# Norm order and two-pass start of the first attention layer's feed-forward in a two-block kernel

## The edit

VectorE's `modulate` goes over all eight latent tiles first and over the context tiles then, with the low part two operations behind; each product has its own count in `xr_ready`. ACT's `split_shifted` follows that order. The high parts of units 2 and 3 move ahead of `split_shifted`; the two copies of the condition stand together behind it, and the Silu table's load behind both. TensorE multiplies the first two pairs (units 0 to 3) in a new function, `columns_apart`: a pass over the latent columns in the order of units 0, 2, 1, 3, then a pass over the context columns in the order 0 to 3, in matmuls of 256 columns; a unit counts as done in the second pass. The loop over the other pairs starts at 1. Layer 1 has latents only at this place, and its order stays. In the places where `xr_ready` is waited for later, the counts go up by 8.

```diff
             def split_shifted(count0, l, shift, n):
-                for k in range(KT):
-                    act.wait_ge(S("xr_ready"), count0 + k + 1)
-                    for c in range(n // SEQ):
+                for c in range(n // SEQ):
+                    for k in range(KT):
+                        act.wait_ge(S("xr_ready"), count0 + KT * c + k + 1)
                         t = slice(c * SEQ, c * SEQ + SEQ)
                         nc.scalar.activation(xh[:, k, t], y[:, k, t], ACT.Identity,
...
                 stream_summed(PH[f"wo{l}"], f"f{l}", n, h)
-                split_shifted((4 + 3 * l) * KT, l, 3, n)
+                if l == 0:
+                    for half in range(2):
+                        u_ = 2 * (PH["gu0"].step0 + 1) + half
+                        high(u_, u_ // SLOTS + 1, u_ % SLOTS)
+                split_shifted((4 + 4 * l) * KT, l, 3, n)
                 if l == 0:
                     for half in range(2):
                         condition_to(csb_late, (half,))
-                        if half:
-                            preload(ACT.Silu)
-                        u_ = 2 * (PH["gu0"].step0 + 1) + half
-                        high(u_, u_ // SLOTS + 1, u_ % SLOTS)
+                    preload(ACT.Silu)
                 gate_up(PH[f"gu{l}"], n, FT * (l + 1))
...
+            def columns_apart(ph, ready):
+                for c, units in enumerate(((0, 2, 1, 3), (0, 1, 2, 3))):
+                    cols = slice(c * SEQ, c * SEQ + SEQ)
+                    for u_ in units:
+                        pair, half = u_ // 2, u_ % 2
+                        if c == 0:
+                            if half == 0:
+                                banks_ready(ph, 0, pair)
+                            unit_ready(ph, 0, pair, half)
+                        slot = (2 * ph.step0 + u_) % SLOTS
+                        for o in range(2):
+                            for kk in range(HALF):
+                                k = HALF * half + kk
+                                if o == 0 and pair == 0:
+                                    pe.wait_ge(S("xl_ready"), ready + c * KT + k + 1)
+                                mm = three(ps[:, 2 * pair + o, cols], wh[:, slot, kk, o * P:o * P + P], wl[:, slot, kk, o * P:o * P + P],
+                                           xh[:, k, cols], xl[:, k, cols], c == 0 and k == 0, k == KT - 1)
+                        if c:
+                            mm.then_inc(units_done, 1)
...
-                features(PH[f"gu{l}"], n, fresh=("xl_ready", XL_COUNT[f"f{l}"] - n // SEQ * KT, n // SEQ))
+                if l == 0:
+                    columns_apart(PH["gu0"], XL_COUNT["f0"] - 2 * KT)
+                features(PH[f"gu{l}"], n, fresh=("xl_ready", XL_COUNT[f"f{l}"] - n // SEQ * KT, n // SEQ), behind=1 - l)
...
             def modulate(l, w, n):
-                parts = [slice(c * SEQ, c * SEQ + SEQ) for c in range(n // SEQ)]
-                def scaled(k):
-                    for c, t in enumerate(parts):
-                        ins = V.scalar_tensor_tensor(y[:, k, t], h[:, k, t], gsc[:, l, w, k, c:c + 1], rstd_ps[:, t],
-                                                     ALU.mult, ALU.mult)
-                    ins.then_inc(S("xr_ready"), 1)
-                def low(k):
-                    for c, t in enumerate(parts):
+                order = [(k, c, slice(c * SEQ, c * SEQ + SEQ)) for c in range(n // SEQ) for k in range(KT)]
+                for at_ in range(len(order) + 2):
+                    if at_ < len(order):
+                        k, c, t = order[at_]
+                        V.scalar_tensor_tensor(y[:, k, t], h[:, k, t], gsc[:, l, w, k, c:c + 1], rstd_ps[:, t],
+                                               ALU.mult, ALU.mult).then_inc(S("xr_ready"), 1)
+                    if at_ >= 2:
+                        k, c, t = order[at_ - 2]
                         xh_count[0] += 1
                         dve.wait_ge(S("xh_ready"), xh_count[0])
                         V.scalar_tensor_tensor(xl[:, k, t], y[:, k, t], mod[:, l, section(l, 3 * w) + k, c:c + 1],
                                                xh[:, k, t].bitcast(F32), ALU.add, ALU.subtract).then_inc(S("xl_ready"), 1)
-                lagged(scaled, low, 2)
```

More of the change, by code:

```diff
@@ L993, in _ @@
                     norm("m0", h, SEQ, 2 * KT)
-                split_part((3 + 2 * l) * KT, l, 0, range(KT), y[:, :, 0:SEQ])
+                split_part((3 + 3 * l) * KT, l, 0, range(KT), y[:, :, 0:SEQ])
                 if l == 0:
@@ L1001, in _ @@
                     for k in range(KT):
-                        split_part(6 * KT, 1, 1, (k,), y[:, :, SEQ:NT])
+                        split_part(7 * KT, 1, 1, (k,), y[:, :, SEQ:NT])
                         if k in (2, 3):
@@ L1151, in joined, with features @@
                                         skip_group_check=True)
-            def features(ph, n, a=xh, b=xl, ktiles=KT, fresh=None, wide=False, within=None, first=0):
+            def features(ph, n, a=xh, b=xl, ktiles=KT, fresh=None, wide=False, within=None, first=0, behind=0):
                 def body(i):
@@ L1180, in features @@
                     body(1)
+                elif behind:
+                    with pe.Fori(behind, ph.iters) as i:
+                        body(i)
                 else:
                     run(pe, ph, body, ph.iters - 1 if within else 0)
+            def columns_apart(ph, ready):
[17 more added lines that the diff above has]
+                            mm.then_inc(units_done, 1)
             def tokens(ph, tiles, within):
```

## The program it belongs to

```python
h  = h  + g_m  * y
hc = hc + cg_m * yc
...
h  = h  + g_f  * swiglu(modulate(rmsnorm_2(h,  norm_ffn[i]), sh_f,  sc_f),  gate_up[i], down[i])
hc = hc + cg_f * swiglu(modulate(rmsnorm_2(hc, norm_ffn[i]), csh_f, csc_f), gate_up[i], down[i])
```

## The kernel as it stood

| | before |
|---|---|
| median of 3 runs | 1428.61 us (1426.51 to 1429.37) |
| profiled execution: span from first to last instruction | 1427.6 us |
| TensorE busy | 1388.2 us, 97% of the span |
| VectorE, ACT, GpSimd busy | 53%, 43%, 60% |
| granted TensorE clock, mean | 0.988 |

### Its profile

One profiled execution on the slowest core, in us unless ns is written; L12 is line 12 of the kernel. 1 busy time (PEld: TensorE's weight loads), 2 busy tenths in 40 slices (PEclk: granted clock), 3 DMA queues, 4 the chain that ended last, 5 costly groups with the idle time before them and its releaser, 6 DMA issues.

```text
span 1427.6 us, 24789 instructions
## 1 busy us (share of the span) xinstructions
PE 1388.2 (97%) x8721; PEld 1224.3 (86%) x8721; DVE 750.8 (53%) x1354; ACT 619.3 (43%) x1001; POOL 851.4 (60%) x424
## 2 busy tenths in 40 slices
PE   9999999999999998899999999999999999999998
PEld 8999999999788886787888888888888788888897
DVE  5986557665534556627556655432514483444411
ACT  6476444445524444624333223222332365555542
POOL 6867887897375476232544443544465443588895
PEclk9999999999899999999999999999999999999999
DMA  7744778894222222023655556553393101455563
GB/s 280 257 130 163 260 280 322 284 316 137 72 89 75 83 65 75 31 89 117 212 184 194 190 193 220 176 178 132 98 238 97 44 28 61 134 191 178 190 207 103
DMA packets 83148, 227.28 MB, mean 159 GB/s; under 512 B 23824, under 2 KB 29200, under 8 KB 82832
## 3 DMA queue, kind: packets, MB, share of 16 engines
q1 hardware_dynamic: 82640, 224.91, 47.0%
q10 hardware_dynamic: 448, 1.57, 0.5%
HBM read 222.26 MB, written 1.05 MB: 156 GB/s over the span
## 4 chain that ended last, share of the span: by engine, by line
PE 43%; issue 32%; POOL 22%; DVE 1%; ACT 1%; DMA 1%; POOLq 0%; SPq 0%; DVEq 0%; ACTq 0%
POOL wl L569 19%; PE ps L1143 8%; PE ps L1145 8%; PE ps L1144 8%; PE ps L1149 6%; PE ps L1150 3%; PE ps L1230 1%; PE ps L1220 1%; PE ps L1221 1%; PE ps L1222 1%; PE ps L1586 1%; PE ps L1244 1%; PE ps L1512 1%; POOL xhl L589 1%; PE ps L1533 1%
## 5 line engine op out<-in xcount | busy, mean ns | idle before, releaser
L569 POOL TENSOR_TENSOR wl<-raw,wh 128x1024 fp32r<-128x1024 f32 x310 | 747.6, 2432 | 503.3 <-ACT wh L679 503.0
L1143 PE MATMUL ps<-xhl,wh 128*128 128x256 f32 (+1 forms) x1312 | 442.8, 338 | 7.8 <-POOL wl L569 2.5
L679 ACT ACTIVATE wh<-raw 128x1024 fp32r<-128x1024 f32 x310 | 321.0, 1055 | 279.2 <-PE ps L1145 200.2
L1145 PE MATMUL ps<-xhl,wl 128*128 128x256 f32 (+1 forms) x1312 | 436.7, 333 | 0.0
L1144 PE MATMUL ps<-xhl,wh 128*128 128x256 f32 (+1 forms) x1312 | 436.7, 333 | 0.0
L1143 PEld LDWEIGHTS ps<-xhl,wh 128*128 128x128 f32 x1312 | 250.2, 191 | 41.1 <-POOL wl L569 5.7
L1145 PEld LDWEIGHTS ps<-xhl,wl 128*128 128x128 f32 x1312 | 250.0, 191 | 24.1
L1144 PEld LDWEIGHTS ps<-xhl,wh 128*128 128x128 f32 x1312 | 250.3, 191 | 22.6
L1143 PE MATMUL ps<-fh,wh 128*128 128x256 f32 (+1 forms) x528 | 168.7, 320 | 0.6 <-POOL wl L569 0.6
L1145 PE MATMUL ps<-fh,wl 128*128 128x256 f32 (+1 forms) x528 | 169.2, 320 | 0.0
L1144 PE MATMUL ps<-fl,wh 128*128 128x256 f32 (+1 forms) x528 | 169.0, 320 | 0.0
(11 more groups left out here) (248 smaller groups left out, 1953.9 us busy)
## 6 DMA issues: line engine op xcount, KB each, us to landing
raw<-wall SPq DMA_DIRECT2D x310, 512.0 KB, 3.5
ada_late<-wada SPq DMA_DIRECT2D x56, 512.0 KB, 3.3
ada<-wada SPq DMA_DIRECT2D x40, 512.0 KB, 5.0
bias<-rpb SPq DMA_DIRECT2D x16, 256.0 KB, 6.1
h<-xin SPq DMA_DIRECT2D x4, 512.0 KB, 5.1
sww<-qk SPq DMA_DIRECT2D x16, 128.0 KB, 2.4
csb<-cond SPq DMA_DIRECT2D x1, 1024.0 KB, 5.6
sw<-u ACTq DMA_DIRECT2D x2, 512.0 KB, 6.4
```

The lines of the kernel that those rows point to most:

```text
L569: nc.gpsimd.tensor_tensor(wl[:, slot, :, :], raw[:, slot, :, :], wh[:, slot, :, :].bitcast(F32), ALU.subtract).then_inc(lo_ready, 1)
L679: nc.scalar.activation(wh[:, slot, :, :], raw[:, slot, :, :], ACT.Copy).then_inc(hi_ready, 1)
L1143: nc.tensor.matmul(o, wa, xa, start=start, stop=False, skip_group_check=True)
L1145: return nc.tensor.matmul(o, wb, xa, start=False, stop=stop, skip_group_check=True)
```

## Expected

TensorE, 97% busy, was taken as the bound, with weights timed by VectorE's last low half. That half 2.54 us late starts the fourth pair at 683.85 against 681.50: 1428.6 + 2.4 = 1431.0 us, range 1428.4 to 1432.9.

## On the chip

Run time stayed within half a per cent, up by 0.2%.

The changed kernel takes 1430.75 us (median of 20 runs, 1428.32 to 1435.68) against 1427.69 us before (median of 20 runs, 1425.51 to 1431.07). The ratio is 1.002, with a 95% interval of 1.0013 to 1.0028: some 3 us slower, at the edge of what I had called no change.

A forecast was written before the change was run, and what follows sets the result against it.

The forecast's parts named there:

- The hold: VectorE's first low halves are blocked while GpSimd subtracts for units 2 and 3; all later VectorE operations come 2.54 us later.
- The feed: Low weights of units 4 and 6, timed by VectorE's last low half; third pair 0.8 us to spare, fourth 0.3.
- TensorE's own sum: First two gate/up pairs: 0.4 us of wait won, 1.3 lost to narrower matmuls, so 0.9 us later.
- steps of 0.120 us: Each 256-column matmul in the two passes: 192 take 23.04 us against 21.76 for 96 of 512 columns.
- No collision: Rival, chance 0.15: VectorE and GpSimd miss each other; fourth pair starts at 681.3 instead of 681.5; -0.2 us, 1428.4.
- Hold without a late feed: Rival, chance 0.07: VectorE is held but loads or conditions come earlier; only TensorE's 0.9 us remains, 1429.5.
- The clock: Rival, chance 0.08: TensorE's clock drops behind the wait at 671.5, costing the third pair 1.5 us; +3.4, 1432.0.

The follow-up runs named there:

- Experiment 1: Kernel before with only the high halves of units 2 and 3 moved ahead of the shifts: ratio 1.0004 to before, stage 248.90 us from the root.
- experiment 4: Changed kernel with the high halves of units 2 and 3 made still earlier, during the output projection: ratio 1.0008 to before, stage 247.14 us from the root.
- Experiment 2: Kernel before with SyncE's first condition load also waiting for unit 2's low half: ratio 1.0024 to before, stage 249.55 us from the root.
- experiment 3: Changed kernel, units 6 and 7 loaded ahead of the condition rows, units 4 and 5 made high behind the first pair's silu: ratio 1.0002 to before.
- experiment 5: Changed kernel with units 2 and 3 copied during the output projection and units 4 to 7 freed from the condition rows: ratio 0.9989 to before.
- experiment 6: Changed kernel with earlier copies and units 4 to 7 freed from condition rows, only the first pair in two passes: ratio 0.9987 to before.

## Afterwards

### Why the prediction was right

**The hold.** Forecast: GpSimd from 1.39 to 6.35 us behind the root, low halves of some 1.3 and 2.2 us, the last one 16.84 us behind the root. Measured: 1.28 to 6.14, 1.35 and 2.18, 16.67. The row of another stage, read as a price for this one, held to a tenth, the 0.27 us between GpSimd's end and VectorE's included (0.28). Experiment 1 makes the hold with the copies alone, experiment 4 removes it by moving them: that they cause it is shown. What in the chip does the holding is not tested by these runs: they show that the operations that are held read `y` and `xh` from SBUF, and that the one that is not held reads the norm from PSUM.

**The feed.** Forecast: it hangs on the last low half, and passes all but 0.3 us of the delay on. Experiment 2 shows it by itself (2.9 us later, 2.5 us lost), and 3 its absence. By the first product, the last low half comes 2.76 us late (12.69 us behind it before, 15.45 after); the stage is 3.15 us longer. The difference is a term that I had taken as unchanged, without a reason: the load of unit 6 takes 5.0 us from issue to ACT's copy (673.77 to 678.78), against 4.3 before. 2.76 + 0.7 - 0.3 = 3.2. That is why TensorE's second wait, at the fourth pair, is 0.85 us and not the 0.5 that I had. In the old order this time stays at 4.2 us even where the load is late (experiments 1 and 2), and in the new order it is 4.8 us in experiment 4, where nothing is held. So it goes with the new order in the five profiles that can show it, one execution each; why, stays open.

**The hold itself was sized a little low**, 2.54 for 2.76, since GpSimd's start follows the root and VectorE's follows the transposes, which in this execution ended 0.4 us earlier behind the root. In experiment 3, where the first product comes 1.62 us behind the root, as in the profile that the forecast was made from, the last low half is 2.35 us late: there 2.54 would have been a little high.

**TensorE's own sum.** Forecast 0.9 us lost with the hold, 0.8 won without: measured 0.7 lost (experiment 3) and 0.9 won (experiment 5; the 0.8 stands in its expectation). The steps of 0.120 us are confirmed by 5 against 6.

**The rivals.** No collision, capped by the feed: this is experiment 4, +0.1 where I gave it -0.2. Hold without a late feed: this is experiment 3. The clock: it did not fall behind the wait at 670 us; the granted clock is 1.00 in every stretch from 668 to 680 us. The medians differ by 3.1 us, and the stage of the one profiled execution by 3.15 from the first product. The forecast of 2.4 was short by the load's 0.7; the 0.2 us that the hold was longer were taken back by the six condition rows, which took 17.6 us from their first issue to the load's instead of 17.8.

**The chances** put 0.62 on within 0.2% and 0.35 on slower; the ratio is 1.002, on the bound itself, with its interval on both sides of it, so the result does not tell which of the two it is. That the time itself comes so close, 1430.75 us measured and 1431.0 forecast, is in part luck: the kernel before took 0.9 us less in these runs than the forecast started from, and the change cost 0.7 us more.

### What to carry to other kernels

When a step is moved earlier to feed one engine, look at which other engine it wakes, and what runs beside that one now: here a copy that was free on ACT woke GpSimd inside VectorE's critical chain. And before a stage's start is made earlier, follow the next few inputs back to what times them; if that is not the engine that was sped up, the gain waits for it, and both must be moved together (each cure alone only brought the stage back to 0.7 and 0.1 us above the old one, and both together won 0.9 us).

### What the runs showed of the hardware that was not expected

The granted clock falls behind the norm's sparse matmuls, but not at a fixed distance from the root. In TensorE's stretches (columns as above), the first microsecond behind the root is partly at the lower level in before, and all at the higher in experiment 6:

```profile
641.16:642.16 1.00, 0.78 (x6) 0.83 0.00 0
```

```profile
639.64:640.64 1.00, 0.78 (x7) 1.00 0.29 41
```

VectorE's first product waits for TensorE's transposes, which fall into this microsecond and the next half, and comes 1.60 us behind the root in the one and 1.22 in the other; over all profiles it moves by 0.46 us. The kernels of experiments 5 and 6 run the same instructions up to the first gate/up matmul, and still the granted clock of this microsecond is 0.85 in 5 and 1.00 in 6, and the first product comes at 1.56 and 1.22 us. So the instructions up to there do not fix it. Each kernel was profiled in one execution only. A comparison of a few tenths in such a stage needs two marks, not one.
